# Gate projections of a recurrence: from three split matmuls to one plain fp32 matmul each, and a ring of 17 slots

## The chip, the cores and the metric

The kernel runs on the eight NeuronCores of one Trainium2 chip, each with the same program and its own 64 of the 512 tokens. The metric is the device time in microseconds of the slowest core. The median of three runs of the kernel before is 455.81 us (455.12 to 456.51). The profiled execution took 455.61 us, and its slowest core, core 6, has a span of 453.8 us; the page and every row below are of that core unless a row names another.

## The reference, cut to what matters

```python
proj = x @ w_in                         # x (512, 2048); q, k, v, gates, x_rnn, g_rnn, merge logits
xc = causal_depthwise_conv(x_rnn, conv_w, conv_b)          # width 4
xb = xc.reshape(B, S, 16, 128)          # 16 channel blocks of 128
r = sigmoid(einsum('bshi,hij->bshj', xb, w_r) + b_r)       # the two gate projections:
i = sigmoid(einsum('bshi,hij->bshj', xb, w_i) + b_i)       # 128x128 weights per block
log_a = -8 * r * softplus(-lam)
h = scan(a=exp(log_a), u=sqrt(1 - exp(2*log_a)) * (i * xc))
y = sigmoid(m_attn) * ((attn * silu(g_attn)) @ w_attn_out) + sigmoid(m_rnn) * ((h * silu(g_rnn)) @ w_rnn_out)
out = layer_norm(alpha * x + y @ w_out)
```

The change concerns the two einsums with `w_r` and `w_i` alone: for each of 16 channel blocks, two products of a 128x128 weight with the convolved input of 128 channels by 512 positions.

## The kernel before, in words

Every core computes the recurrence input and the scan for all 512 positions (channels on the partitions, positions along the free axis), and everything else for its own 64 tokens.

Two kinds of matmul stand in the program. The projection of `x` to the recurrence input (`recurrence_part`, L850 to L852) splits both operands into a high and a low part of type fp32r and issues three matmuls per product: high by high, high by low, low by high. The projections of the core's own tokens (`own_unit`, L886) are plain fp32 matmuls with 64 tokens as the weights; the two matmuls of a unit write two halves of the PSUM partitions, and the profile shows two records for each, so four records to a unit.

The gates (`recurrent_gates`, L889 to L900) are of the first kind: per channel block, three matmuls for each of two gates. Their operands are split ahead of them: ScalarE copies the gate weights and the convolved input to `gate_hi` and `xc_hi` (L423, L429), VectorE subtracts to get `gate_lo` and `xc_lo` (L583, L588).

The order is a list of steps. After eight first steps ("A", projection of block 0, keys and values) come the blocks c = 1 to 15 with four steps each: at (c, 0) TensorE does the first half of block c's recurrence input and then the gates of block c - 1; at (c, 2) the second half; at (c, 1) and (c, 3) five or six own units each. The last steps ("T") hold the gates of block 15, the residual, and 42 own units, the last 32 of them for the output projection (`out<-mixed_t`).

Weights arrive in units of 512 KB (128 partitions by 1024 floats) in a ring `raw` of `RING` slots, loaded by SyncE's DMA queue in the order of `STREAM` (L323 to L346). A table worked out before the program (L127 to L136) gives each unit the slot that comes free first, and SyncE waits for that slot (`slot_free`). An own unit's slot is free when TensorE has used it, an input unit's (`wx`) when VectorE has made its low part. Between own units the stream has two `wx` units per block. When the input projection is done, `raw_more` gives 16 further slots where the split x lay (eight after each half of block 15). Behind the second `wx` unit of block a, SyncE also loads that block's gate weights (128 KB) into one of two buffers (L343 to L346), and for this waits until the buffer's former content, block a - 2, has been split (`gate_lo_ready`).

Of the kernel before, what the change touches and what calls it, by code (L numbers as in the profile page):

```python
# [12 lines left out]
P = 128  # L13
# [17 lines left out]
XU = KT // UK  # L31
HK = KT // 2
AT_K = HEADS * HD // P
RING = 16

# [108 lines left out]
def hybrid_layer(nc, x_units, kv_units, wx_units, own_units, gate_units, chan, constants, one_hot,  # L146
                 table, sinks, key_valid, keep, ln, out):
    with ExitStack() as ctx:
        def sb(name, shape, dt=F32, where=ctx):
            return where.enter_context(nc.sbuf_tensor(name, shape, dt))  # L150
# [34 lines left out]

        x_own = sb("x_own", [P, KT, OWN])
        xc = sb("xc", [P, 2, S])
        xc_hi = sb("xc_hi", [P, S], F32R)
        xc_lo = sb("xc_lo", [P, S], F32R)
        g_rnn = sb("g_rnn", [P, 2, CHUNK])  # L190
        attn_t = sb("attn_t", [P, AT_K, OWN])
        gate_raw = sb("gate_raw", [P, 2, 2 * P])
        gate_hi = sb("gate_hi", [P, 2 * P], F32R)
        gate_lo = sb("gate_lo", [P, 2 * P], F32R)

        ident = sb("ident", [P, 3, P])
        chan_sb = sb("chan_sb", [P, KT, 8])
# [45 lines left out]
        zeros_ready = sem("zeros_ready")  # L243
        first_landed = [sem(f"first_landed{i}") for i in range(4)]
        gate_landed = [sem("gate_landed0"), sem("gate_landed1")]
        gate_hi_ready, gate_lo_ready = sem("gate_hi_ready"), sem("gate_lo_ready")
        ident_landed, chan_landed = sem("ident_landed"), sem("chan_landed")
        table_landed, small_landed = sem("table_landed"), sem("small_landed")
        table_filled = sem("table_filled")
# [14 lines left out]
        sig_gr_ready = sem("sig_gr_ready")  # L264
        gr_turned, gr_saved = sem("gr_turned"), sem("gr_saved")
        conv_begun, conv_tap = sem("conv_begun"), sem("conv_tap")
        xc_hi_ready, xc_lo_ready = sem("xc_hi_ready"), sem("xc_lo_ready")
        gates_done = sem("gates_done")
        sig_r_ready, sig_i_ready, gated_x = sem("sig_r_ready"), sem("sig_i_ready"), sem("gated_x")
        decay_sq_ready, tanh_ready, decay_ready = sem("decay_sq_ready"), sem("tanh_ready"), sem("decay_ready")  # L270
# [35 lines left out]
        @block.sync  # L306
        def _(sp_eng):
            def slot_free(s):

                before = BEFORE_IT[s]  # L310
                if before is None:
                    return
                kind, a, b = before
                if kind == "x":
                    sp_eng.wait_ge(x_lo_ready, x_number(UK * a + 1))
                elif kind == "wx":
                    sp_eng.wait_ge(wx_lo_ready, wx_number(a, b))
                elif kind == "kv":
                    sp_eng.wait_ge(items_done, DONE["first", a, 0])
                else:  # L320
                    sp_eng.wait_ge(items_done, DONE[before])

            for s, item in enumerate(STREAM):  # L323
                kind, a, b = item
                if kind == "x":
                    src = x_units[a]
                elif kind == "kv":
                    src = kv_units[a]
                elif kind == "wx":
                    src = wx_units[2 * a + b]  # L330
                else:
                    src = own_units[OWN_UNITS.index(item)]
                if s == 0:

                    raw_x, raw_w = raw_of(("x", 0, 0)), raw_of(("wx", 0, 0))
                    for piece, (x_cols, w_cols) in enumerate([(slice(0, S), slice(0, UK * P)), (slice(S, UNIT), slice(UK * P, UNIT))]):
                        sp_eng.dma_start(raw_x[:, x_cols], x_units[0][:, x_cols]).then_inc(first_landed[piece], 16)
                        sp_eng.dma_start(raw_w[:, w_cols], wx_units[0][:, w_cols]).then_inc(first_landed[2 + piece], 16)
                if s < 2:
                    continue  # L340
                slot_free(s)
                sp_eng.dma_start(raw_of(item), src).then_inc(landed_sem(item), 16)  # L342
                if kind == "wx" and b == 1:  # L343
                    if a >= 2:
                        sp_eng.wait_ge(gate_lo_ready, a - 1)
                    sp_eng.dma_start(gate_raw[:, a % 2, :], gate_units[a]).then_inc(gate_landed[a % 2], 16)  # L346
            for p in range(2):
                sp_eng.wait_ge(normed, p + 1)
                sp_eng.dma_start(out[:, p, :], z[:, p, :]).then_inc(stored, 16)
            sp_eng.wait_ge(stored, 32)  # L350
# [28 lines left out]
        def _(act):  # L379
# [36 lines left out]
                A(xc[:, t % 2, :], xr_bank[:, t % 2, :], ACT.Identity, scale=chan_sb[:, t, 3:4], bias=chan_sb[:, t, 4:5]  # L416
                  ).then_inc(conv_begun, 1)

            def gate_high(t):
                act.wait_ge(gate_landed[t % 2], 16 * (t // 2 + 1))  # L420
                if t >= 1:
                    act.wait_ge(gates_done, t)
                A(gate_hi[:, :], gate_raw[:, t % 2, :], ACT.Copy).then_inc(gate_hi_ready, 1)  # L423

            def convolved_high(t):
                act.wait_ge(conv_tap, 3 * t + 3)
                if t >= 1:
                    act.wait_ge(gates_done, t)
                A(xc_hi[:, :], xc[:, t % 2, :], ACT.Copy).then_inc(xc_hi_ready, 1)  # L429

            def gate_sigmoids(t):
                act.wait_ge(gates_done, t + 1)
                if t >= NR:
# [47 lines left out]
            for step in STEPS:  # L481
# [16 lines left out]
                elif j == 0 and c != "T":  # L498
                    if c == 1:
                        convolution_begin(0)  # L500
                        gate_high(0)
                        A(kv_prev[:, :], misc[:, 0, :], ACT.Copy).then_inc(kv_prev_saved, 1)
                        A(kv_own[:, :], own_bank[OWN:P, 0, :], ACT.Copy).then_inc(kv_half, 1)
                        convolved_high(0)
                    wx_high(c, 1)
                elif j == 1 and c != "T":
                    gate_sigmoids(c - 1)
                    for g in GROUPS:
                        if SIGMOID_AT.get(g) == step:
                            group_sigmoid(g)  # L510
                    decays(c - 1)
                    if c == ATT + 2:
                        act.wait_ge(turned, 1)
                        A(probs_prev[:, :, :].rearrange("p a n -> p (a n)"), misc[:, 0, :], ACT.Copy).then_inc(prev_saved, 1)
                elif j == 2 and c != "T":
                    if c + 1 < KT:
                        wx_high(c + 1, 0)
                    if c == ATT:
                        softmax_exp()
                elif j == 3 and c != "T":  # L520
                    convolution_begin(c)
                    if c == ATT + 2:
                        act.wait_ge(turned, 2)
                        A(probs_prev[:, :, :].rearrange("p a n -> p (a n)"), misc[:, 0, :], ACT.Copy).then_inc(prev_saved, 1)
                    gate_high(c)
                    norm_root(c - 1)
                    convolved_high(c)
                elif j == 1:
                    gate_sigmoids(KT - 1)
                    decays(KT - 1)  # L530
                    norm_root(KT - 1)
                elif j in (4, 5):
                    act.wait_ge(mixed_turned, j - 3)
                    turned_to(mixed_t[:, 8 * (j - 4):8 * (j - 3), :], gate_bank[:, j - 4, :]).then_inc(mixed_kept, 1)
# [8 lines left out]
        def _(dve):  # L543
# [28 lines left out]
            def convolution_taps(t):  # L572
                dve.wait_ge(conv_begun, t + 1)
                for tap in range(3):
                    back = tap + 1
                    if tap:
                        dve.wait_ge(conv_tap, 3 * t + tap)
                    V.scalar_tensor_tensor(xc[:, t % 2, back:S], xr_bank[:, t % 2, 0:S - back], chan_sb[:, t, 3 - back:4 - back],  # L578
                                           xc[:, t % 2, back:S], ALU.mult, ALU.add).then_inc(conv_tap, 1)

            def gate_low(t):
                dve.wait_ge(gate_hi_ready, t + 1)
                V.tensor_tensor(gate_lo[:, :], gate_raw[:, t % 2, :], gate_hi[:, :], ALU.subtract  # L583
                                ).then_inc(gate_lo_ready, 1)

            def convolved_low(t):
                dve.wait_ge(xc_hi_ready, t + 1)
                V.tensor_tensor(xc_lo[:, :], xc[:, t % 2, :], xc_hi[:, :], ALU.subtract).then_inc(xc_lo_ready, 1)  # L588

            def gate_input(t):  # L590
                dve.wait_ge(sig_i_ready, t + 1)
# [131 lines left out]
            for step in STEPS:  # L723
# [18 lines left out]
                elif j == 0 and c != "T":  # L742
                    if c == 1:
                        convolution_taps(0)
                        gate_low(0)
                        dve.wait_ge(kv_half, 1)
                        V.tensor_tensor(kv_own[:, :], own_bank[0:OWN, 0, :], kv_own[:, :], ALU.add).then_inc(bank_read[0], 1)
                        convolved_low(0)
                    wx_low(c, 1)
                elif j == 1 and c != "T":  # L750
                    if c == 1:
# [25 lines left out]
                elif j == 3 and c != "T":  # L777
                    if c == ATT + 2:
                        own_probs(1)
                    convolution_taps(c)  # L780
                    gate_low(c)
                    convolved_low(c)
                    if c == 1:
                        dve.wait_ge(small_landed, 64)
                    recurrence(c - 1)
# [54 lines left out]
        def _(pe):  # L840
# [46 lines left out]
                ins.then_inc(items_done, 1)  # L887

            def recurrent_gates(t):  # L889
                pe.wait_ge(gate_lo_ready, t + 1)  # L890
                pe.wait_ge(xc_lo_ready, t + 1)
                if t >= 1:
                    pe.wait_ge(sig_i_ready, t)
                for n in range(2):
                    hi = gate_hi[:, n * P:n * P + P]
                    lo = gate_lo[:, n * P:n * P + P]
                    mm(gate_bank[:, n, :], hi, xc_hi[:, :], start=True, stop=False)  # L897
                    mm(gate_bank[:, n, :], hi, xc_lo[:, :], start=False, stop=False)  # L898
                    ins = mm(gate_bank[:, n, :], lo, xc_hi[:, :], start=False, stop=True)  # L899
                ins.then_inc(gates_done, 1)  # L900

            def turn_blocks(bank, src):
# [239 lines left out]
```

## Time and profile before

| what | value |
|---|---|
| median of three runs | 455.81 us |
| profiled execution | 455.61 us |
| span of its slowest core (core 6) | 453.8 us |
| spans of the eight cores | 449.2 to 453.8 us |
| PE busy | 433.7 us (96%) |
| VectorE (DVE) busy | 194.8 us (43%) |
| ScalarE (ACT) busy | 210.8 us (46%) |
| moved by DMA | 140.46 MB, mean 309 GB/s |

Matmuls are pipelined: a record's duration is longer than the time that it adds. What a matmul adds is read from the distance between two starts, which the text calls its pitch. PEld are the weight loads, which run beside the matmuls. "Idle before" and the brackets behind a row give the engine's idle time ahead of the instruction and what ended it.

### The profile page before, as it was taken

How to read it: one execution, taken by the hardware profiler on the slowest of the kernel's cores; microseconds unless marked ns; L12 is line 12 of the kernel's file. 1: busy time of each engine (PE TensorE's matmuls, PEld its weight loads, DVE VectorE, ACT ScalarE, POOL GpSimd, SP SyncE). 2: the span in 40 equal slices, each digit the busy share in tenths (PEclk: the TensorE clock that was granted, in tenths of full speed). 3: DMA queues.
4: the chain of work that ended last, by engine and by line, in shares of the span. 5: the costliest groups of instructions: out<-in, count | busy, mean ns of one | idle time of the engine just before them, and what ended most of it. 6: DMA issues, size and time to landing. Idle time of an engine off the chain costs nothing.

```text
span 453.8 us, 5020 instructions; the slowest of 8 cores (449.2 to 453.8 us)
## 1 busy us (share of the span) xinstructions
PE 433.7 (96%) x1916; PEld 241.5 (53%) x1916; DVE 194.8 (43%) x300; ACT 210.8 (46%) x276; POOL 8.9 (2%) x19
## 2 busy tenths in 40 slices
PE   6599999999999999999999999999999999988993
PEld 3356655555555666565556555655565556542321
DVE  3486545453546244353535343525252525343003
ACT  3465445454755443545354645554545554670000
POOL 4000100000000001000000000000000000000000
PEclk9999999999999999999999999999999999998998
DMA  7999999999999999999999999999998989999991
GB/s 194 264 350 322 283 291 343 335 340 318 324 338 338 318 311 296 322 341 326 332 327 320 313 314 299 331 288 332 320 311 296 322 253 336 335 343 339 303 346 63
DMA packets 40887, 140.46 MB, mean 309 GB/s; under 512 B 4725, under 2 KB 6949, under 8 KB 40864
## 3 DMA queue, kind: packets, MB, share of 16 engines
q1 hardware_dynamic: 39744, 136.86, 91.6%
q0 software_dynamic: 1120, 3.29, 3.9%
q8 instruction: 15, 0.25, 0.2%
q14 instruction: 8, 0.07, 0.0%
HBM read 138.55 MB, written 1.57 MB: 309 GB/s over the span
## 4 chain that ended last, share of the span: by engine, by line
PE 78%; DMA 15%; DVE 2%; ACT 2%; SPq 1%; issue 1%; DVEq 0%
PE own_bank L886 30%; PE xr_bank L850 13%; PE xr_bank L851 12%; PE xr_bank L852 12%; DMA raw<-own_units 6%; PE misc L886 6%; DMA raw_more<-own_units 4%; DMA raw<-x_units 4%; PE gate_bank L897 2%; PE gate_bank L898 2%; PE gate_bank L899 2%; SPq L342 1%; PE misc L926 1%; DVE xt L561 1%; DVE kv_lo L566 1%
## 5 line engine op out<-in xcount | busy, mean ns | idle before, releaser
L886 PE MATMUL own_bank<-raw,x_own 128*64 128x512 f32 x512 | 115.4, 597 | 0.6 <-DMA raw<-own_units 0.6
L850 PE MATMUL xr_bank<-xt,wx_hi 128*128 128x512 f32 x256 | 105.1, 410 | 4.4 <-DVE xt L561 2.2
L851 PE MATMUL xr_bank<-xt,wx_hi 128*128 128x512 f32 x256 | 101.1, 395 | 0.0
L852 PE MATMUL xr_bank<-xt,wx_lo 128*128 128x512 f32 x256 | 100.9, 394 | 0.0
L850 PEld LDWEIGHTS xr_bank<-xt,wx_hi 128*128 128x128 f32 x256 | 48.3, 189 | 43.1 <-issue 29.0
L886 PEld LDWEIGHTS own_bank<-raw,x_own 128*64 128x64 f32 x512 | 34.5, 136 | 67.4 <-issue 65.8
L578 DVE SCALAR_TENSOR_TENSOR xc<-xr_bank,chan_sb,xc 128x511 f32<-128x511 f32 (+2 forms) x48 | 35.9, 748 | 57.0 <-ACT xc L416 55.9
L570 DVE TENSOR_TENSOR wx_lo<-raw,wx_hi 128x1024 fp32r<-128x1024 f32 x31 | 37.9, 1222 | 51.1 <-ACT wx_hi L408 51.0
L852 PEld LDWEIGHTS xr_bank<-xt,wx_lo 128*128 128x128 f32 x256 | 48.6, 190 | 10.9
L851 PEld LDWEIGHTS xr_bank<-xt,wx_hi 128*128 128x128 f32 x256 | 48.5, 190 | 8.8
L435 ACT ACTIVATE rec<-gate_bank,chan_sb 128x512 f32<-128x512 f32 x16 | 11.0, 688 | 87.9 <-PE gate_bank L899 87.9
L416 ACT ACTIVATE xc<-xr_bank,chan_sb 128x512 f32<-128x512 f32 x16 | 12.4, 776 | 73.5 <-PE xr_bank L852 67.7
L592 DVE TENSOR_TENSOR drive<-drive,xc 128x512 f32<-128x512 f32 x16 | 11.1, 692 | 75.5 <-ACT drive L436 75.5
L408 ACT ACTIVATE wx_hi<-raw 128x1024 fp32r<-128x1024 f32 x31 | 32.3, 1043 | 2.6 <-DMA raw<-wx_units 2.6
L886 PE MATMUL misc<-raw,h_own 128*64 128x512 f32 x120 | 28.9, 627 | 2.7 <-DVE h_own L616 2.7
L444 ACT ACT_TABLE_LOAD x16 | 20.5, 1283 | 1.5 <-DVE scales L646 1.3
L435 ACT ACT_TABLE_LOAD x16 | 20.5, 1283 | 0.3
L452 ACT ACT_TABLE_LOAD x16 | 20.5, 1283 | 0.3
L609 DVE TENSOR_TENSOR_SCAN norm<-rec,drive 128x512 f32<-128x512 f32 x16 | 19.6, 1225 | 1.7
L886 PEld LDWEIGHTS misc<-raw,h_own 128*64 128x64 f32 x120 | 8.4, 141 | 19.3 <-issue 15.8
L886 PE MATMUL own_bank<-raw,mixed_t 128*64 128x512 f32 x64 | 14.8, 597 | 0.7 <-DMA raw<-own_units 0.7
L886 PE MATMUL own_bank<-raw_more,mixed_t 128*64 128x512 f32 x64 | 14.7, 596 | 0.3 <-DMA raw_more<-own_units 0.3
(148 smaller groups left out, 377.1 us busy)
## 6 DMA issues: line engine op xcount, KB each, us to landing
raw<-own_units SPq DMA_DIRECT2D x190, 512.0 KB, 12.7
raw<-wx_units SPq DMA_DIRECT2D x31, 512.0 KB, 14.2
raw_more<-own_units SPq DMA_DIRECT2D x18, 512.0 KB, 17.5
raw<-kv_units SPq DMA_DIRECT2D x8, 512.0 KB, 17.9
raw<-x_units SPq DMA_DIRECT2D x7, 512.0 KB, 18.8
gate_raw<-gate_units SPq DMA_DIRECT2D x16, 128.0 KB, 15.7
bias_rows<-g_rnn POOLq DMA_DIRECT2D x1, 1024.0 KB, 13.9
ln_gb<-ln POOLq DMA_DIRECT2D x4, 256.0 KB, 10.6
```

The lines of the kernel that those rows point to most:

```text
L408: A(wx_hi[:, h, :], raw_of(("wx", t, h)), ACT.Copy).then_inc(wx_hi_ready, 1)
L416: A(xc[:, t % 2, :], xr_bank[:, t % 2, :], ACT.Identity, scale=chan_sb[:, t, 3:4], bias=chan_sb[:, t, 4:5]).then_inc(conv_begun, 1)
L435: A(rec[:, t % NR, :], gate_bank[:, 0, :], ACT.Sigmoid, bias=chan_sb[:, t, 5:6]).then_inc(sig_r_ready, 1)
L444: A(decay_sq[:, :], rec[:, t % NR, :], ACT.Exp, scale=scales[:, 2, t:t + 1]).then_inc(decay_sq_ready, 1)
L452: A(norm[:, :], norm[:, :], ACT.Sqrt).then_inc(norm_ready, 1)
L570: V.tensor_tensor(wx_lo[:, h, :], raw_of(("wx", t, h)), wx_hi[:, h, :], ALU.subtract).then_inc(wx_lo_ready, 1)
L578: V.scalar_tensor_tensor(xc[:, t % 2, back:S], xr_bank[:, t % 2, 0:S - back], chan_sb[:, t, 3 - back:4 - back], xc[:, t % 2, back:S], ALU. ...
L609: V.tensor_tensor_scan(norm[:, :], rec[:, t % NR, :], drive[:, t % NR, :], 0.0, ALU.mult, ALU.add).then_inc(scan_done, 1)
L850: mm(bank, hi, xt[:, k, 0, :], start=(k == 0), stop=False)
L851: mm(bank, hi, xt[:, k, 1, :], start=False, stop=False)
L852: return mm(bank, lo, xt[:, k, 0, :], start=False, stop=(k == KT - 1))
L886: ins = mm(bank[rows], tokens[:, k, :], weights[:, CHUNK * n:CHUNK * n + CHUNK], start=(k == 0 and kind != "out"), stop=(k == last))
```

## The change

The gates become one plain fp32 matmul each, straight from `gate_raw` and `xc`. The four split steps go, with their tiles and semaphores (6 KB per partition). SyncE's wait ahead of a gate load is now for `gates_done`, which TensorE counts up after a block's gates, in place of `gate_lo_ready`. The ring gets a 17th slot (4 KB per partition), so the table gives each later unit another slot.

```diff
-RING = 16
+RING = 17
...
-        xc_hi = sb("xc_hi", [P, S], F32R)
-        xc_lo = sb("xc_lo", [P, S], F32R)
...
-        gate_hi = sb("gate_hi", [P, 2 * P], F32R)
-        gate_lo = sb("gate_lo", [P, 2 * P], F32R)
...
                 if kind == "wx" and b == 1:
                     if a >= 2:
-                        sp_eng.wait_ge(gate_lo_ready, a - 1)
+                        sp_eng.wait_ge(gates_done, a - 1)
                     sp_eng.dma_start(gate_raw[:, a % 2, :], gate_units[a]).then_inc(gate_landed[a % 2], 16)
...
-            def gate_high(t):
-                act.wait_ge(gate_landed[t % 2], 16 * (t // 2 + 1))
-                if t >= 1:
-                    act.wait_ge(gates_done, t)
-                A(gate_hi[:, :], gate_raw[:, t % 2, :], ACT.Copy).then_inc(gate_hi_ready, 1)
-
-            def convolved_high(t):
-                act.wait_ge(conv_tap, 3 * t + 3)
-                if t >= 1:
-                    act.wait_ge(gates_done, t)
-                A(xc_hi[:, :], xc[:, t % 2, :], ACT.Copy).then_inc(xc_hi_ready, 1)
...
                     convolution_taps(c)
-                    gate_low(c)
-                    convolved_low(c)
...
             def recurrent_gates(t):
-                pe.wait_ge(gate_lo_ready, t + 1)
-                pe.wait_ge(xc_lo_ready, t + 1)
+                pe.wait_ge(gate_landed[t % 2], 16 * (t // 2 + 1))
+                pe.wait_ge(conv_tap, 3 * t + 3)
                 if t >= 1:
                     pe.wait_ge(sig_i_ready, t)
                 for n in range(2):
-                    hi = gate_hi[:, n * P:n * P + P]
-                    lo = gate_lo[:, n * P:n * P + P]
-                    mm(gate_bank[:, n, :], hi, xc_hi[:, :], start=True, stop=False)
-                    mm(gate_bank[:, n, :], hi, xc_lo[:, :], start=False, stop=False)
-                    ins = mm(gate_bank[:, n, :], lo, xc_hi[:, :], start=False, stop=True)
+                    ins = mm(gate_bank[:, n, :], gate_raw[:, t % 2, n * P:n * P + P], xc[:, t % 2, :], start=True, stop=True)
                 ins.then_inc(gates_done, 1)
```

On TensorE, step (9, 0), before: the end of the first half of block 9, the gates of block 8, and the first own units behind them.

```order
L852 MATMUL xr_bank<-xt,wx_lo 128x512
L897 MATMUL gate_bank<-xc_hi,gate_hi 128x512 [waits sig_i_ready,xc_lo_ready,gate_lo_ready]
L898 MATMUL gate_bank<-xc_lo,gate_hi 128x512
L899 MATMUL gate_bank<-xc_hi,gate_lo 128x512
L897 MATMUL gate_bank<-xc_hi,gate_hi 128x512
L898 MATMUL gate_bank<-xc_lo,gate_hi 128x512
L899 MATMUL gate_bank<-xc_hi,gate_lo 128x512
L886 MATMUL own_bank<-raw,x_own 64x512 [waits raw_landed14]
```

The same place in the changed program, whose lines are numbered anew (L817 is the former L852, L851 the former L886).

```order
L817 MATMUL xr_bank<-xt,wx_lo 128x512
L860 MATMUL gate_bank<-xc,gate_raw 128x512 [waits sig_i_ready,conv_tap,gate_landed0]
L860 MATMUL gate_bank<-xc,gate_raw 128x512
L851 MATMUL own_bank<-raw,x_own 64x512 [waits raw_landed7]
L851 MATMUL own_bank<-raw,x_own 64x512
```

Six matmuls have become two, at the same place between the same neighbours, and the waits are for the taps of the convolution and the landed weights themselves.

On SyncE's queue, before: the loads around the gate weights of block 10.

```order
L342 DMA raw<-own_units 128x1024 [waits items_done] x3
L342 DMA raw<-wx_units 128x1024 [waits items_done]
L346 DMA gate_raw<-gate_units 128x256 [waits gate_lo_ready]
L342 DMA raw<-own_units 128x1024 [waits items_done] x2
L342 DMA raw<-own_units 128x1024 [waits wx_lo_ready]
L342 DMA raw<-own_units 128x1024 [waits items_done] x3
```

The same loads in the changed program, where L336 is the former L342 and L340 the former L346.

```order
L336 DMA raw<-own_units 128x1024 [waits items_done] x2
L336 DMA raw<-wx_units 128x1024 [waits items_done]
L340 DMA gate_raw<-gate_units 128x256 [waits gates_done]
L336 DMA raw<-own_units 128x1024 [waits items_done] x3
L336 DMA raw<-own_units 128x1024 [waits wx_lo_ready]
L336 DMA raw<-own_units 128x1024 [waits items_done] x2
```

The gate load keeps its place in the stream but waits for TensorE's gates; the slot that VectorE frees now comes one unit later in the stream, and three units with slots already used stand between.

## Rows read from the trace of the kernel before

**Rows 1.** The page: its first line, and PE's busy time, share and instructions.
```profile
span 453.8 us, 5020 instructions; the slowest of 8 cores (449.2 to 453.8 us)
PE 433.7 (96%) x1916; PEld 241.5 (53%) x1916; DVE 194.8 (43%) x300; ACT 210.8 (46%) x276; POOL 8.9 (2%) x19
```

**Rows 2.** Windows: stretch, length, busy us of PE, PEld, DVE, ACT, POOL; clock, DMA.
```profile
240.00:362.00 122.00, 122.00 (x534) 71.07 (x530) 50.49 (x74) 60.60 (x76) 0.00 (x0) 1.00 0.97 313
384.00:410.00 26.00, 23.32 (x128) 12.18 (x128) 10.99 (x18) 15.82 (x20) 0.00 (x0) 1.00 1.00 337
```

**Rows 3.** Two waits of TensorE in its timeline (start us, length us, instruction).
```profile
62.37 1.08 PE L886 MATMUL own_bank<-raw,x_own 128*64 128x512 f32 x4 [0.61 <-DMA raw<-own_units]
...
409.79 1.94 PE L886 MATMUL misc<-raw,h_own 128*64 128x512 f32 x4 [2.68 <-DVE h_own L616]
```

**Rows 4.** TensorE's timeline at the end, output projection.
```profile
424.60 6.61 PE L886 MATMUL own_bank<-raw_more,mixed_t 128*64 128x512 f32 x30
431.04 8.80 PE L886 MATMUL own_bank<-raw,mixed_t 128*64 128x512 f32 x40
440.17 1.08 PE L886 MATMUL own_bank<-raw,mixed_t 128*64 128x512 f32 x4 [0.33 <-DMA raw<-own_units]
...
445.21 1.08 PE L886 MATMUL own_bank<-raw_more,mixed_t 128*64 128x512 f32 x4 [0.17 <-DMA raw_more<-own_units]
```

**Rows 5.** Chain that ended last (start, length), the load of the last unit.
```profile
425.33 19.74 DMA raw_more<-own_units
```

**Rows 6.** TensorE's timeline, gates of block 8 and the own unit behind them.
```profile
247.42 0.39 PE L897 MATMUL gate_bank<-xc_hi,gate_hi 128*128 128x512 f32 x1
...
248.55 0.39 PE L899 MATMUL gate_bank<-xc_hi,gate_lo 128*128 128x512 f32 x1
248.87 1.51 PE L886 MATMUL own_bank<-raw,x_own 128*64 128x512 f32 x6
```

**Rows 7.** Plain fp32 at one place in the array, and split matmuls, all early.
```profile
L953 PE MATMUL gate_bank<-g_rnn_t x10: 631/631/685, 2.0 to 5.9; 64*64 64x256 f32 x10
...
9.73 0.63 PE L852 MATMUL xr_bank<-xt,wx_lo 128*128 128x512 f32 x1
10.16 0.63 PE L850 MATMUL xr_bank<-xt,wx_hi 128*128 128x512 f32 x1
...
L971 PE MATMUL misc<-g_rnn,table_sb x2: 376/381/386, 33.9 to 34.1; 33*16 33x256 f32 x2
...
33.88 0.60 PE L971 MATMUL misc<-g_rnn,table_sb 33*16 33x256 f32 x2
```

**Rows 8.** SyncE's timeline: gate loads, loads behind one, first load to raw_more.
```profile
240.57 0.65 SPq L346 DMA_DIRECT2D gate_raw<-gate_units  x1
241.27 3.62 SPq L342 DMA_DIRECT2D raw<-own_units  x3
...
263.05 0.58 SPq L346 DMA_DIRECT2D gate_raw<-gate_units  x1
...
384.28 4.69 SPq L342 DMA_DIRECT2D raw_more<-own_units  x8
```

**Rows 9.** What SyncE waited for (us in total, times, longest).
```profile
SPq L342 <- PE own_bank L886: 161.9, 127, 6.3
...
SPq L346 <- DVE gate_lo L583: 0.7, 1, 0.7
```

**Rows 10.** The page, DMA issues: KB each, median us to landing.
```profile
raw<-own_units SPq DMA_DIRECT2D x190, 512.0 KB, 12.7
```

**Rows 11.** What ScalarE waits for at the gates (us in total, times, longest).
```profile
ACT rec L435 <- PE gate_bank L899: 87.9, 16, 7.5
```

**Rows 12.** Core 4: its span, and its output projection on TensorE.
```profile
core 4: 451.2 us, clock 0.991
...
430.42 11.33 PE L886 MATMUL own_bank<-raw,mixed_t 128*64 128x512 f32 x52
441.57 1.89 PE L886 MATMUL own_bank<-raw_more,mixed_t 128*64 128x512 f32 x8
```

More of the change, by code:

```diff
@@ L245, in hybrid_layer @@
         gate_landed = [sem("gate_landed0"), sem("gate_landed1")]
-        gate_hi_ready, gate_lo_ready = sem("gate_hi_ready"), sem("gate_lo_ready")
         ident_landed, chan_landed = sem("ident_landed"), sem("chan_landed")
@@ L266, in hybrid_layer @@
         conv_begun, conv_tap = sem("conv_begun"), sem("conv_tap")
-        xc_hi_ready, xc_lo_ready = sem("xc_hi_ready"), sem("xc_lo_ready")
         gates_done = sem("gates_done")
@@ L500, in _ @@
                         convolution_begin(0)
-                        gate_high(0)
                         A(kv_prev[:, :], misc[:, 0, :], ACT.Copy).then_inc(kv_prev_saved, 1)
                         A(kv_own[:, :], own_bank[OWN:P, 0, :], ACT.Copy).then_inc(kv_half, 1)
-                        convolved_high(0)
                     wx_high(c, 1)
@@ L524, in _ @@
                         A(probs_prev[:, :, :].rearrange("p a n -> p (a n)"), misc[:, 0, :], ACT.Copy).then_inc(prev_saved, 1)
-                    gate_high(c)
                     norm_root(c - 1)
-                    convolved_high(c)
                 elif j == 1:
@@ L579, in convolution_taps @@
                                            xc[:, t % 2, back:S], ALU.mult, ALU.add).then_inc(conv_tap, 1)
[L581 to L588, printed above, removed]
             def gate_input(t):
@@ L744, in _ @@
                         convolution_taps(0)
-                        gate_low(0)
                         dve.wait_ge(kv_half, 1)
                         V.tensor_tensor(kv_own[:, :], own_bank[0:OWN, 0, :], kv_own[:, :], ALU.add).then_inc(bank_read[0], 1)
-                        convolved_low(0)
                     wx_low(c, 1)
```

## Prediction, made before the changed kernel ran

> **What bounds the kernel now.** The page comes first: TensorE is busy for 433.7 of 453.8 us [rows 1]. A share alone could hide waits, so the windows are next: from 240 to 362 us TensorE is busy for 122.00 of 122.00 us, while the DMA engines are at 0.97 [rows 2]. TensorE's timeline then shows how few waits there are. At 62.37 it waits 0.61 us for a transfer, and at 409.79 it waits 2.68 us for the last block's scan (`h_own`) [rows 3]. Between them it follows its own order. So any time put on TensorE there is paid in full, and ScalarE and VectorE, which wait 87.9 us for the gates alone [rows 11], give nothing back by doing less.
>
> The end is different. Thirty records, 7.5 units, take from 424.60 to 431.04, so a unit costs 0.859 us when nothing is late. From 431.04 to 445.21 there are 14 units in 14.17 us, where 14 x 0.859 = 12.03 would do [rows 4]: 2.1 us go to transfers that land late. The chain says the same: the last unit was issued at 425.33 and landed 19.74 us later [rows 5]. The loads are in a backlog there, the DMA share is 1.00 at 337 GB/s [rows 2], so a unit of 512 KB takes 0.524 MB / 337 GB/s = 1.56 us against the 0.86 us that TensorE needs. The backlog begins when `raw_more` comes free at 384.28 [rows 8]. Before that SyncE waits for TensorE, 161.9 us in all [rows 9]: TensorE sets the pace and the DMA follows.
>
> So two things set the end on core 6: TensorE's sum, and the drain of loads behind 384.28, which hides up to 2.1 us of TensorE's sum.
>
> **The change part by part.**
>
> *Gates on TensorE.* Before, the first of six starts at 247.42, the last at 248.55: five pitches in 1.13 us, 0.227 each, so six cost 1.36 us; the own unit behind them starts 0.32 after the last, 0.09 over the pitch, for the change of shape [rows 6]. After there are two plain fp32 matmuls of 128x128 weights by 512 columns. The trace has none of just this shape, so I bound it. The warm-up is plain fp32 at one place in the array, 256 columns: ten records for five matmuls from 2.0 to 5.9, nine pitches of 0.43. In the same first 11 us a split matmul of 512 columns also has a pitch of 0.43 (9.73 to 10.16). So a plain record costs twice a split one per column, and a plain matmul has two records: four times in all [rows 7]. Later, at full pace, the table product (256 columns, alone in the array) has two records of 0.38 us that together last 0.60, a pitch of 0.22 [rows 7]; for 512 columns 0.44. The own units give 0.43 per record as a lower end, but only because a unit's 0.859 holds two pairs of records side by side, in two halves of the array [rows 4]; a gate fills the whole width, and its two matmuls can't stand side by side. The upper end is twice the split pitch, 2 x 0.227 = 0.454, and with a further 0.09 per block if going from split to plain costs a change of its own, as [rows 6] show for a change of shape. I take 0.44, from the row that is alone in the array. A block's gates then cost 4 x 0.44 = 1.76 us against 1.36: +0.40 us (ends +0.36 and +0.45, or +0.54 with the change).
>
> The first block's 0.40 lies ahead of the wait at 62.37 and goes into its 0.61 [rows 3]. The other fifteen have no cover: 15 x 0.40 = 6.0 us (5.4 to 8.1). Block 15's gates count as well, since the chain from them to `h_own` is what TensorE waits for at 409.79 [rows 3].
>
> The Trainium skill (FP8 and Floating Point Precision, TensorE Precision Notes) has a rule that speaks against this change: true fp32 takes four passes through the array, each high and low half against each. By that rule at 0.227 a pass a block's gates would be eight passes for six, and the fifteen would add 15 x 0.45 = 6.8 us in place of 6.0; the doubling per record in [rows 7] agrees with it, and so does the second record.
>
> *Splits that go.* Per block two copies on ScalarE and two subtractions on VectorE. They lie beside TensorE's matmuls and TensorE doesn't wait for them, so they are worth 0. At the last block the gates of block 15 stand behind own units, not behind the split, so nothing comes earlier there either.
>
> *Ring of 17.* While the DMA follows TensorE, a 17th slot puts it one unit further ahead and TensorE's time doesn't change: 0. When the backlog begins, one unit more has landed or is under way, so the drain ends one unit earlier against TensorE: up to 1.56 us, and at least 0.
>
> *SyncE's new wait.* Before, the wait ahead of a gate load cost 0.7 us, once [rows 9]. Now the load of block 10's gates, issued at 240.57, waits until block 8's gates are through, about 248.9 [rows 6]: 8.3 us, in which SyncE issues nothing. Behind it in the queue stand three own units that were issued from 241.27 on [rows 8], and one more for the 17th slot. These units find 12.7 us from issue to landing now [rows 10], and a ring of 16 is filled more than a block ahead of its use (the next gate load comes 22.5 us later, at 263.05 [rows 8]), so their landing moves by up to 8 us within a lead of 10 us or more. I cost it at nothing for TensorE. If that cover is gone, the price is the 17th slot's gain and one unit of the drain. The last such wait is for block 13's gates, five blocks of 22.5 us later at about 361, so the backlog that begins at 384.28 has 23 us without one ahead of it.
>
> *Sum on core 6.* By TensorE: 455.6 + 6.0 - 2.1, since the late transfers at the end are overtaken, gives 459.5. By the drain: it starts after `raw_more` is free, and thirteen lengthened gates (blocks 1 to 13) lie ahead of that: 13 x 0.40 = +5.2, less 1.56 for the ring, +3.6: 459.2. The later one counts. The two are close, so a few units will still be late: I put 0.2 on top. **459.7 us**, 0.9% slower. The profiled execution at 455.61 lies 0.2 under the median of the runs shown, which is no difference here. A check from another core: core 4 has no late unit at the end, 13 units in 11.15 us, 0.858 each, and a span of 451.2 [rows 12]; with 6.0 and the 1.8 us outside the span it would reach 459.0, so the floor isn't core 6's alone.
>
> **The rivals.**
>
> *The transfers keep the end.* SyncE's new wait lets the DMA run dry in every block, the ring's gain is lost, and the drain begins with one unit less. For: the DMA has little to spare, 0.97 in the middle [rows 2], and 8.3 us without an issue against 12.7 to landing [rows 10] is tight late in the program. Against: four units are then issued at once, and 23 us pass between the last such wait and 384.28. The end is then 13 x 0.40 = 5.2 later, or 6.8 with a unit lost: 460.8 to 462.4.
>
> *The transfers hide it.* If the DMA at 0.97 to 1.00 [rows 2] were the bound all along, TensorE's 6 us would fill waits and the time stay at 455.8. For: the share. Against: SyncE's 161.9 us of waiting for TensorE [rows 9] and a TensorE without idle time for 122 us.
>
> *A plain matmul is cheaper than I read it.* This is the one that ends faster. If a full-width plain record of 512 columns took one split pitch, 0.227, a block's gates would cost 4 x 0.227 = 0.91 against 1.36, -0.45, which decides at a record below 0.34 us. Fifteen blocks: -6.8 by TensorE; the drain moves by 13 x 0.45 + 1.56 = 7.4, so about 449. For: the 2 x 0.43 of an own unit would fit if its halves did not run side by side. Against: the warm-up and the table product, which run alone and cost double [rows 7].
>
> **How the numbers follow.** The forecast has 0.68. Its own range: 15 x 0.36 - 2.1 gives 458.9, less 1.4 for the spread of the runs shown (455.12 to 456.51) 457.5; 15 x 0.54 - 2.1 gives 461.6. The transfers keep the end: 0.18. They hide it: 0.08. The cheap matmul: 0.06. The range 457.4 to 462.4 holds the first two but for a little. A difference under 0.3% can't be told from none here: faster has the 0.06 of the last rival, the same 0.08, slower 0.86.
>
> **What would show it.** The gates' four records per block at a pitch near 0.44, and 1.85 us from the first gate to the own unit behind it, not 1.45. TensorE busy without idle time as before from 62 to 406 us, its position 6 us later at the wait for `h_own`, and fewer or no late transfers in the output projection. SyncE's gate loads waiting for the gates, some 8 us each, fourteen times, without an idle TensorE behind them. The forecast is wrong if a gate record has a pitch below 0.34, if TensorE waits for transfers in the middle of the program, or if the late transfers at the end grow instead of going.

## The result and the profile after

The changed kernel takes 463.38 us (median of four runs, 463.0 to 465.89) beside 456.16 for the kernel before on the same chip (455.12 to 456.65): a ratio of 1.0164, interval 1.0134 to 1.0194. It is slower, as forecast, but by 7.2 us where 3.9 were expected, and 463.38 lies above the range of 457.4 to 462.4. In some executions, of the kernel before too, the cores of one die show a lower granted clock and the time is longer (524.16 us once, at 0.81 to 0.85 on one die); times and ratios here leave these out. The profiled execution took 465.89 us, 2.5 over its own median and 10.3 over the profiled one of before; the rows of after are those of core 7, its slowest.

The first line of the page and its busy times come first, then two stretches of the windows (columns as in [rows 2]).

```profile
span 464.1 us, 4862 instructions; the slowest of 8 cores (457.1 to 464.1 us)
PE 440.3 (95%) x1884; PEld 233.0 (50%) x1884; DVE 178.6 (38%) x268; ACT 196.0 (42%) x244; POOL 8.9 (2%) x19
240.00:362.00 122.00, 122.00 (x516) 66.18 (x516) 46.23 (x65) 58.22 (x68) 0.00 (x0) 1.00 0.97 307
384.00:410.00 26.00, 26.00 (x132) 14.92 (x132) 8.43 (x14) 11.24 (x14) 0.00 (x0) 1.00 1.00 341
```

TensorE is busy for 6.6 us more than in [rows 1], 440.3 for 433.7, and in the middle it still has no idle time, as in [rows 2]. The missing time is not there. Next the gates of block 8 on TensorE's timeline, which answer to [rows 6]: the start, the length, and what runs.

```profile
250.77 0.39 PE L817 MATMUL xr_bank<-xt,wx_lo 128*128 128x512 f32 x1
251.00 1.88 PE L860 MATMUL gate_bank<-xc,gate_raw 128*128 128x512 f32 x4
252.81 1.51 PE L851 MATMUL own_bank<-raw,x_own 128*64 128x512 f32 x6
```

The two plain matmuls show four records, and the own unit starts 1.81 us after the first of them; before, it was 248.87 - 247.42 = 1.45 [rows 6]. A block costs 0.36 more, and fifteen cost 5.4.

Then SyncE: its waits (total, times, longest), the ones for the gates, for the own units and what PE waits for; the loads around the gate weights of block 10; and the first load into `raw_more`.

```profile
SPq L340 <- PE gate_bank L860: 118.0, 14, 10.6
SPq L336 <- PE own_bank L851: 97.1, 91, 6.3
PE own_bank L851 <- DMA raw<-own_units: 7.9, 19, 1.3
242.92 0.33 SPq L336 DMA_DIRECT2D raw<-wx_units  x1
252.91 0.33 SPq L340 DMA_DIRECT2D gate_raw<-gate_units  x1
253.28 3.85 SPq L336 DMA_DIRECT2D raw<-own_units  x6
...
389.88 8.32 SPq L336 DMA_DIRECT2D raw_more<-own_units  x8
```

From 243.25 to 252.91 SyncE issues nothing, and then six units within 3.85 us. Before, the gate load followed at once and the units behind it were issued as their slots came free [rows 8]. The wait for gates took 0.7 us once [rows 9]; now it takes 118.0 us in 14 stops. The wait for own units falls from 161.9 [rows 9] to 97.1, because much of it now passes inside these stops.

The end is where the two profiles part. TensorE's timeline of the output projection, which answers to [rows 4]; a bracket gives the idle time ahead and what ended it:

```profile
416.05 2.80 PE L851 MATMUL misc<-raw,h_own 128*64 128x512 f32 x12 [2.69 <-DVE h_own L585]
...
436.49 1.08 PE L851 MATMUL own_bank<-raw,mixed_t 128*64 128x512 f32 x4
437.80 1.08 PE L851 MATMUL own_bank<-raw,mixed_t 128*64 128x512 f32 x4 [0.23 <-DMA raw<-own_units]
439.54 1.08 PE L851 MATMUL own_bank<-raw,mixed_t 128*64 128x512 f32 x4 [0.66 <-DMA raw<-own_units]
440.98 1.08 PE L851 MATMUL own_bank<-raw,mixed_t 128*64 128x512 f32 x4 [0.36 <-DMA raw<-own_units]
442.78 1.08 PE L851 MATMUL own_bank<-raw,mixed_t 128*64 128x512 f32 x4 [0.71 <-DMA raw<-own_units]
...
455.47 1.08 PE L851 MATMUL own_bank<-raw,mixed_t 128*64 128x512 f32 x4 [0.16 <-DMA raw<-own_units]
```

From 436.49 to 455.47 each of the last 13 units waits for its transfer. Thirteen steps take 18.98 us where 13 x 0.859 = 11.17 would do: 7.8 us, against 2.1 on core 6 before. The text below calls this sum the late time of a core. On the other cores of before it is 0 to 2.6 us; in this execution of after every core has some, 2.5 to 7.8.

The 10.26 us by which the last unit starts later (455.47 for 445.21) divide so. Up to the wait for `h_own`, TensorE is 416.05 - 409.79 = 6.26 later. Some 1.1 of this arose by 75 us, where six units of core 7 wait 2.9 us for transfers, as not every core does; the other 5.1 are the fifteen gates, 5.4 by the reading above. The wait for `h_own` itself is unchanged, 2.69 for 2.68 [rows 3]. Behind it come 4.0: 5.7 more late time, less 1.7, because before the first units after that wait ran slow (last section). So on this core the late time is as large as the gates' cost.

### The profile page after: what moved, and what is told of

Read it like the earlier page. It is cut to its first block, busy times and chain, and to the rows that moved or that the text cites. A ratio compares the mean times of both kernels' runs of the same rounds, so it can differ in the third digit from the quotient of the medians.

```text
span 464.1 us, 4862 instructions; the slowest of 8 cores (457.1 to 464.1 us)
## 1 busy us (share of the span) xinstructions
PE 440.3 (95%) x1884; PEld 233.0 (50%) x1884; DVE 178.6 (38%) x268; ACT 196.0 (42%) x244; POOL 8.9 (2%) x19
## 4 chain that ended last, share of the span: by engine, by line
PE 77%; DMA 17%; SPq 2%; ACT 1%; DVE 1%; issue 1%; DVEq 0%
PE own_bank L851 26%; DMA raw<-own_units 13%; PE xr_bank L815 13%; PE xr_bank L816 11%; PE xr_bank L817 11%; PE gate_bank L860 6%; PE misc L851 5%; DMA raw<-kv_units 4%; SPq L336 1%; PE own_bank L832 1%; PE misc L887 1%; PE misc L824 1%; PE misc L826 0%; PE misc L825 0%; PE misc L909 0%
## 5 line engine op out<-in xcount | busy, mean ns | idle before, releaser
L851 PE MATMUL own_bank<-raw,x_own 128*64 128x512 f32 x512 | 116.3, 598 | 2.9 <-DMA raw<-own_units 2.9
L817 PE MATMUL xr_bank<-xt,wx_lo 128*128 128x512 f32 x256 | 100.4, 392 | 0.0
L851 PEld LDWEIGHTS own_bank<-raw,x_own 128*64 128x64 f32 x512 | 34.2, 136 | 74.7 <-issue 66.8
L817 PEld LDWEIGHTS xr_bank<-xt,wx_lo 128*128 128x128 f32 x256 | 48.4, 189 | 10.7
L851 PE MATMUL misc<-raw,h_own 128*64 128x512 f32 x124 | 28.0, 596 | 2.7 <-DVE h_own L585 2.7
L860 PE MATMUL gate_bank<-xc,gate_raw 128*128 128x512 f32 x64 | 30.1, 593 | 0.0
L851 PE MATMUL own_bank<-raw,mixed_t 128*64 128x512 f32 x68 | 17.8, 607 | 5.0 <-DMA raw<-own_units 5.0
L851 PEld LDWEIGHTS misc<-raw,h_own 128*64 128x64 f32 x124 | 8.4, 137 | 20.1 <-issue 16.5
```

The source lines that it names most:

```text
L817: return mm(bank, lo, xt[:, k, 0, :], start=False, stop=(k == KT - 1))
L851: ins = mm(bank[rows], tokens[:, k, :], weights[:, CHUNK * n:CHUNK * n + CHUNK], start=(k == 0 and kind != "out"), stop=(k == last))
L860: ins = mm(gate_bank[:, n, :], gate_raw[:, t % 2, n * P:n * P + P], xc[:, t % 2, :], start=True, stop=True)
```

## The experiments

Four of them start from the kernel after, six from the kernel before. Each ratio is against the kernel before on the same chip; runs of different chips are compared by their ratios, since the kernel before itself takes 455.6 to 457.0 us from chip to chip. The question was where the late time comes from: from SyncE's wait for `gates_done`, or from the longer gates and the new ring.

**Three gate buffers.** After, with a third buffer for the gate weights. Block a's load then waits for block a - 3's gates, which are long done.

```diff
-        gate_raw = sb("gate_raw", [P, 2, 2 * P])
+        gate_raw = sb("gate_raw", [P, 3, 2 * P])
...
-                    if a >= 2:
-                        sp_eng.wait_ge(gates_done, a - 1)
-                    sp_eng.dma_start(gate_raw[:, a % 2, :], gate_units[a]).then_inc(gate_landed[a % 2], 16)
+                    if a >= 3:
+                        sp_eng.wait_ge(gates_done, a - 2)
+                    sp_eng.dma_start(gate_raw[:, a % 3, :], gate_units[a]).then_inc(gate_landed[a % 3], 16)
...
```

> The changed kernel with a third buffer for the gate weights, so that a gate load waits for the gates of three blocks ago, which are long done when it is issued. Theory A (the new wait stops SyncE for 8 to 10 us in each block, the DMA queues run dry, and the loads of the output projection land late): the wait before the gate loads goes from 118 us to under 10 us, the late units in the output projection go from some 13 to at most 6, and the time falls from 463.4 to 459 to 460.5, which is 15 blocks of +0.36 us on TensorE less the 1 to 2 us of late transfers that are overtaken. Theory B (the plain gates themselves cost more than their pitch shows, the wait is covered): 463. Theory C (the other order of slots that the ring of 17 gives is what delays the loads): 463.

460.08 us, 1.0077 (1.005 to 1.0104): of the 1.64% that the change cost, 0.87 are gone, some 4.0 us. SyncE's queue around the same gate load, its waits for own units, and TensorE's tail (core 7, the slowest):

```profile
242.93 0.33 SPq L336 DMA_DIRECT2D raw<-wx_units  x1
243.30 0.50 SPq L340 DMA_DIRECT2D gate_raw<-gate_units  x1
243.85 11.28 SPq L336 DMA_DIRECT2D raw<-own_units  x6
SPq L336 <- PE own_bank L851: 172.6, 122, 8.1
436.47 8.75 PE L851 MATMUL own_bank<-raw,mixed_t 128*64 128x512 f32 x40
446.44 1.08 PE L851 MATMUL own_bank<-raw,mixed_t 128*64 128x512 f32 x4 [1.22 <-DMA raw<-own_units]
```

The same six units are issued over 11.28 us as slots come free. TensorE reaches its tail at the same time as in after, 436.47 for 436.49, but there ten units then run without a wait. Six of the eight cores have no late time at all, core 7 has 2.6.

**The wait alone, in the kernel before.** The split gates and the ring of 16 stay; only SyncE's semaphore changes.

```diff
-                        sp_eng.wait_ge(gate_lo_ready, a - 1)
+                        sp_eng.wait_ge(gates_done, a - 1)
```

> The kernel before with one edit: the gate load waits for gates_done, as in the changed kernel, in place of gate_lo_ready. Gates, splits and ring stay as they were. Theory A: the stop of SyncE alone makes the loads late; TensorE's own sum is unchanged, so all of the loss stands in waits for transfers, 4 to 7 us: 460 to 463. Theory B: 456, as before, with the waits on SyncE and nothing behind them. Theory C: 456.

460.26 us, 1.0069 (1.0045 to 1.0094). One semaphore costs 0.69%, 3.2 us, without any of the rest. Its two wait rows on the slowest core (core 5):

```profile
SPq L346 <- PE gate_bank L899: 105.1, 14, 9.4
SPq L342 <- PE own_bank L886: 116.6, 107, 7.1
```

It has the same 14 stops, and late time on every core, 2.8 to 6.6 us. The product of the two ratios, 1.0077 x 1.0069 = 1.0147, lies inside the interval of the whole change: the wait and the rest add up.

**Ring of 16 in the kernel after.**

```diff
-RING = 17
+RING = 16
```

> The changed kernel with the ring back at 16 slots. Theory A: the 17th slot is worth up to one unit of 512 KB, 1.5 us, to a DMA that is late: 463.5 to 465. Theory B: 463.4, no difference. Theory C: the old order of slots comes back and with it most of the loss goes: 459 to 460.

464.81 us, 1.0171 (1.0124 to 1.0219). By the ratios (1.0164 with 17 slots) the slot is worth 0.3 us here, which the intervals don't resolve. The 17th slot doesn't heal the stops, and it isn't what harms.

**The gate load placed later.** After, with the same two buffers and the same wait, but block a's gate load put behind the first `wx` unit of block a + 1, by which time the gates it waits for are nearly always through.

```diff
-                if kind == "wx" and b == 1:
-                    if a >= 2:
-                        sp_eng.wait_ge(gates_done, a - 1)
+                if s in GATE_BEHIND:
+                    g = GATE_BEHIND[s]
+                    if g >= 2:
+                        sp_eng.wait_ge(gates_done, g - 1)
...
```

> The changed kernel with each gate load moved six places later in SyncE's queue, behind the first input unit of the next block, with two buffers and the same wait. By then the gates it waits for are through. Theory A: as with three buffers, 459 to 460.5, and the wait before the gate loads nearly gone. Theory B and theory C: 463.

461.5 us, 1.01 (1.0049 to 1.0151; four runs). The queue and the tail on its slowest core (core 6):

```profile
257.70 0.33 SPq L337 DMA_DIRECT2D raw<-wx_units  x1
258.08 0.43 SPq L342 DMA_DIRECT2D gate_raw<-gate_units  x1
440.22 12.19 PE L853 MATMUL own_bank<-raw,mixed_t 128*64 128x512 f32 x56
```

There is no stop, and the last 14 units run in 12.19 us without one late, on the other cores with at most 0.3 us of late time. The semaphore is the same as in after, so the cost is the place in the queue at which SyncE waits. That it ended 1.4 over the three buffers is within the intervals and was not followed up.

**The ring alone, in the kernel before.** The 17th slot needs 4 KB, which was found by laying `xc_hi` and `xc_lo` over tiles that are free at that time.

```diff
-RING = 16
+RING = 17
...
+        parts_place = ExitStack()
+        xc_lo = sb("xc_lo", [P, NR, S], F32R, where=parts_place)
+        xc_hi = sb("xc_hi", [P, NR, S], F32R, where=parts_place)
+        parts_place.close()
...
```

> The kernel before (split gates, the old wait) with the ring of 17 alone: the parts of the convolved input lie in the two buffers of rec and drive that are free at that time, which makes room for the slot. If the 17th slot shortens the drain of loads at the end by a unit and nothing else, the late units of the output projection (2.1 us on core 6 before) mostly go and the time falls by 0.5 to 2 us from 456.5: 454.5 to 456. If the ring is worth nothing where TensorE sets the pace: 456.5. If the new order of slots costs something: over 457.

456.44 us beside 457.0, 0.9977 (0.9956 to 0.9999; ten runs). It is a little faster than before, and the only one of these kernels that is. Its tail on core 0, the slowest, has no late unit:

```profile
435.23 12.19 PE L888 MATMUL own_bank<-raw,mixed_t 128*64 128x512 f32 x56
```

**Which stops cost.** Two kernels, again from the kernel before: the changed wait for blocks 2 to 8 alone, and for blocks 9 to 15 alone, seven stops each.

```diff
-                        sp_eng.wait_ge(gate_lo_ready, a - 1)
+                        sp_eng.wait_ge(gates_done if a < 9 else gate_lo_ready, a - 1)      # early
+                        sp_eng.wait_ge(gates_done if a >= 9 else gate_lo_ready, a - 1)     # late
```

> The kernel before with the changed wait ahead of the gate loads of blocks 2 to 8 only, up to about 200 us. Theory A1 (a stop costs only where the queue behind it is short; early the loads wait 17 to 20 us in the queues, so DMA works on): 456 to 457, as before. Theory A2 (the DMA has so little to spare that every stop is kept to the end): half of the 3.6 us that all 14 stops cost, 458 to 458.5.

> The same for blocks 9 to 15 only, from about 217 to 362 us. Theory A1: nearly all of the 3.6 us that all 14 stops cost, 459.5 to 460.5. Theory A2: half, 458 to 458.5.

Early 457.46 us, 1.0006 (0.9987 to 1.0025); late 460.22, 1.0074 (1.0051 to 1.0097). The late seven cost as much as all fourteen, the early seven nothing that shows. The waits of each (core 3 and core 5), and the median time from issue to landing of the own units, which stands last in a row: of those issued from 100 to 200 us with early stops, from 240 to 360 us before (core 6), and from 240 to 360 us with late stops.

```profile
SPq L346 <- PE gate_bank L899: 43.8, 7, 9.4
raw<-own_units SPq DMA_DIRECT2D x46, 512.0 KB, 15.2
```

```profile
raw<-own_units SPq DMA_DIRECT2D x59, 512.0 KB, 7.9
```

```profile
SPq L346 <- PE gate_bank L899: 56.8, 7, 8.4
raw<-own_units SPq DMA_DIRECT2D x60, 512.0 KB, 10.4
```

From 100 to 200 us a unit lands 15 us after its issue: the DMA engines have work for 15 us, and a stop of 6 us passes over it. From 240 us on a unit lands 7.9 us after its issue, and a stop is 8.1 us long: the engines run out of work. The early stops do leave a small mark: as the mean of the eight cores' windows, 311 GB/s for 323 before from 150 to 200 us, 0.6 MB. From 200 to 318 us, where no stop comes, that kernel moves 0.7 MB more than before. So the time left until the end counts beside the landing time, and no run here separates the two. The early stops are somewhat shorter (43.8 / 7 = 6.3 us each for 8.1), so length and place both changed; but a cost by length would have left the early ones some 2.6 of the late ones' 3.4 us, where the early kernel's interval ends at 1.1 us. The windows show the engines' dip at the first late stop (the last two columns: DMA share, GB/s), on core 5, first before, then with late stops:

```profile
200.00:240.00 40.00, 40.00 (x178) 22.24 (x175) 18.98 (x29) 22.10 (x28) 0.00 (x0) 1.00 0.95 318
```

```profile
200.00:240.00 40.00, 40.00 (x178) 24.22 (x178) 15.71 (x23) 17.46 (x24) 0.00 (x0) 1.00 0.87 288
```

**Three buffers with a ring of 16.** The kernel of the first experiment with one more edit. This leaves the plain gates alone, without a stop and without the slot.

```diff
-RING = 17
+RING = 16
```

> The changed kernel with three gate buffers, so without the stops, and the ring back at 16. The plain gates are then all that is left of the change. By TensorE's sum and the drain at the end: 15 x 0.36 = 5.4 us more, 2.1 less where late units are overtaken or, by the drain with a ring of 16, 13 x 0.36 = 4.7 more: 459.5 to 461.2, that is up to 1.5 us over the same kernel with 17 slots (460.1).

461.08 us, 1.0085 (1.0054 to 1.0115). So the plain gates alone cost 0.85%, 3.9 us. With the slot it was 0.77%: 0.4 us less, which the intervals don't resolve.

**How far back a stop still counts.** If the DMA engines caught up between stops, only the last stop ahead of the final backlog would matter; if they never did, all late ones would add up. From the kernel before, the changed wait for blocks 14 and 15 alone, and for blocks 9 to 13 alone.

```diff
-                        sp_eng.wait_ge(gate_lo_ready, a - 1)
+                        sp_eng.wait_ge(gates_done if a >= 14 else gate_lo_ready, a - 1)         # last two
+                        sp_eng.wait_ge(gates_done if 9 <= a < 14 else gate_lo_ready, a - 1)     # middle
```

> The kernel before with the changed wait ahead of the gate loads of blocks 14 and 15 alone, about 331 to 362 us. Theory L1 (what a stop lets the DMA lose is kept, since it has little to spare, so the loss is the sum over the late stops): two of the seven late stops, about 1 us of the 3.5: 457 to 458. Theory L2 (only the state of the queue at the start of the backlog at the end counts, so the last stops make the loss): 459.5 to 460.5.

> The same for blocks 9 to 13 alone, about 217 to 317 us. Theory L1: five of the seven late stops, about 2.5 us: 459 to 460. Theory L2: 45 us without a stop ahead of 362 let the DMA catch up: 456.5 to 457.5.

The last two: 459.74 us, 1.0092 (1.0066 to 1.0118). Two stops make the whole loss. The stretch that holds them, on core 1, the slowest: first its waits and windows, then the same windows of core 1 before. The last two rows of each part the stops: the first ends at 342.7 us, the second at 365.2.

```profile
SPq L346 <- PE gate_bank L899: 16.0, 2, 8.4
330.00:362.00 32.00, 32.00 (x141) 17.89 (x140) 15.59 (x23) 17.65 (x22) 0.00 (x0) 1.00 0.79 260
331.00:353.50 22.50, 22.50 (x100) 12.90 (x96) 9.05 (x13) 11.13 (x15) 0.00 (x0) 1.00 0.71 227
353.50:376.00 22.50, 22.50 (x99) 12.96 (x98) 9.05 (x13) 11.79 (x15) 0.00 (x0) 1.00 0.99 338
```

```profile
330.00:362.00 32.00, 32.00 (x142) 19.24 (x140) 13.15 (x20) 14.97 (x19) 0.00 (x0) 1.00 0.97 320
331.00:353.50 22.50, 22.50 (x102) 12.94 (x100) 8.54 (x13) 10.92 (x15) 0.00 (x0) 1.00 0.97 317
353.50:376.00 22.50, 22.50 (x102) 12.98 (x100) 9.07 (x14) 11.81 (x16) 0.00 (x0) 1.00 0.93 308
```

TensorE is busy for 32.00 of 32.00 us in both. The engines move 260 GB/s for 320: over 32 us that is 1.9 MB, 3.7 units, or 5.7 us at the 337 GB/s of [rows 2]. All of it is lost at the first of the two stops; in the stretch of the second the engines move more than before, and 0.7 MB come back. In the tail this core has 3.7 us of late time, other cores up to 6.9.

The middle five: 457.75 us beside 455.59, 1.0058 (1.0034 to 1.0082). They cost too, though the last of them ends at 318 us on core 3, some 66 us before the first load into `raw_more` (384.28 on core 6 of before [rows 8]), so the lag is not wholly caught up in that time. But 0.92 and 0.58 together are more than the 0.74 of all seven late stops: stops don't add up.

The windows of one block (22.5 us) say why, as means over the eight cores of one execution each. Only the first stop costs the engines anything: 248 GB/s for 318 before with the last two, 262 for 320 with the middle five, 269 for 320 with all seven late ones. In the blocks of the stops behind it, taken together, they move as much as before or more: 328 for 306, 312 for 312, 314 for 312. That fits the landing times: after a stop the units held back are issued at once, and with late stops an own unit lands 10.4 us after its issue (core 5, above), more than the next stop's 8.1 us. What the first stop lost is paid back slowly. Summed from 218.5 to 384 us, against before, some 0.4 MB are still owed with the middle five, 0.8 with all late ones and 1.1 with the last two, in the order of the three ratios; at 337 GB/s that is 1.3, 2.5 and 3.2 us, where the ratios give 2.6, 3.4 and 4.2; the rest of about 1 us stays open. Neither theory holds alone.

## Why the prediction missed

**Gates on TensorE: right, a little high.** Four records to a block were forecast, two for each matmul, and 0.40 more per block; 0.36 was measured, the lower end. The 0.09 for going from split to plain does not arise: the first gate starts 0.23 after the last split matmul (250.77 to 251.00), one split pitch. The 1.81 to the own unit also hold the change of width behind the gates, 0.09 in [rows 6], so the four records take 1.72, 0.43 each. The Trainium skill (FP8 and Floating Point Precision, TensorE Precision Notes) has four passes through the array for true fp32. At 0.227 a pass, eight passes to a block would be an estimate of 1.82 us, 0.45 more than before; the measurement, 0.36 a block, decides.

**Splits that go: right.** ScalarE is busy for 196.0 us and VectorE for 178.6, where it was 210.8 and 194.8, and the wait for `h_own` stays at 2.69.

**Ring of 17: right, within its bounds.** 0 to 1.56 was the bound; 1.0 us in the kernel before (0.23%). With three buffers the ratios give 0.4 us and with the stops 0.3, neither resolved.

**The sum without the stops: right.** The forecast treated the wait as free, and the kernel with three buffers, in which it is free, takes 0.77% more, 3.5 us, where 3.9 were forecast. Some of this closeness is luck: the gates were put 0.6 us too high, and core 7, the slowest, still has 2.6 us of late time. The late units are overtaken as forecast on six cores of eight.

**SyncE's new wait: this step failed.** It read "I cost it at nothing for TensorE". The count and the length were right (14 stops of 118.0 / 14 = 8.4 us; 8.3 was forecast; six units stood behind one, where four were reckoned), and so was that TensorE has no idle time behind them in the middle. The price was not: 3.2 us by the wait alone, some 4.0 by taking it out again. The late transfers at the end grew, which the forecast had named as a sign that it is wrong. Three things were read wrongly.

- The landing time. 8.3 us was set against 12.7 us [rows 10], the median of the whole program. In the stretch where the stops count it is 7.9 us, less than a stop. A landing time of 8 us says that the engines have some 8 us of work in hand, and it had to be read there.
- Whose cover it was. A ring filled a block ahead covers TensorE, and did: 122.00 of 122.00 us. It doesn't cover the engines, which stand at 0.97 [rows 2] and make up what they miss only slowly. What is still missing when the middle ends is owed to the drain at the end.
- The 23 us without a stop ahead of 384.28. At 0.97 a stretch of 23 us has 0.7 us of spare DMA time, and two stops at the very end of the program's middle cost 1.9 MB on core 1. The middle stops show that 66 us don't wholly suffice either: of the 1.3 MB that the first of them cost, 0.4 are still owed at 384 us.

The rival "the transfers keep the end" had this mechanism, with a chance of 0.18. Its price lost one unit of the drain. From the first load into `raw_more` to the last unit it was 445.21 - 384.28 = 60.9 us before; in after that load is issued at 389.88 and the last unit starts at 455.47, 65.6 us. The 5.6 us by which it starts later are the thirteen lengthened gates, 13 x 0.36 = 4.7 where 5.2 were forecast, and most of the 1.1 that core 7 had lost by 75 us; the 4.7 us by which it then takes longer are three units of 1.56, where the forecast had it up to one unit shorter and the rival at most one longer.

## What to carry to other kernels

A wait put into a queue that issues loads has two prices: one for the engine that uses the data, which a filled ring hides, and one for the DMA engines, which only the loads already issued hide. Compare the length of the stop with the time from issue to landing in that very stretch, and look at the DMA share there: near 1.00 little is made up later, and the bill comes where the loads are the end. The cure is to make the wait come true before the queue reaches it, by a further buffer or a later place in the queue, and both worked here with the semaphore that had cost 3.2 us.

## What the runs showed of the hardware

A stop of SyncE holds back everything behind it in program order, though slots were free: 9.66 us without an issue, then six units at once. The Trainium skill (DMA: Bandwidth & Descriptors, Anatomy of one DMA — SWDGE (gpsimd) path) says that DMA engines don't wait on semaphores and that the wait is made by the issuing sequencer ahead of dispatch. That section is on GpSimd's path; on SyncE's queue here the trace agrees, with the gap from 243.25 to 252.91.

TensorE's clock after the wait for `h_own` was not the same from core to core. Before, on core 6, it fell. The window behind that wait (granted clock third from the end) and the first units:

```profile
409.00:414.00 5.00, 4.21 (x12) 1.17 (x12) 2.08 (x4) 0.00 (x0) 0.00 (x0) 0.66 1.00 352
```

The two units that start at 409.79 [rows 3] take until 413.22, 1.72 each for 0.86: half speed, the lower of the two levels, after 2.68 us without a matmul. In after the wait is as long, 2.69 us, and core 7's three units (`x12` at 416.05) take 2.80 us: full pace, with a granted clock of 1.00 from 414 to 421 us. Six of eight cores fell in the profiled execution of before, two in that of after. It is worth 1.7 us to a core, and no run here shows what decides which cores fall.
